# Every second weight chunk of a block compression in two single passes, with the blocks' high and low halves side by side as stationary columns

**Profile.** The page is one execution under the profiler, slowest core; times in us unless marked ns, Lnnn a source line. Parts: engine busy times, 40 slices in busy tenths (PEclk is TensorE's granted clock), DMA queues, the critical chain, the costliest instruction groups (busy, mean ns, idle before and its releaser), DMA issues.

```text
span 2237.1 us, 37145 instructions
## 1 busy us (share of the span) xinstructions
PE 2120.5 (95%) x13960; PEld 1843.9 (82%) x13960; DVE 1515.0 (68%) x2370; ACT 1195.8 (53%) x1668; POOL 301.0 (13%) x187
## 2 busy tenths in 40 slices
PE   7999999999998999999997899999989989999997
PEld 6988779999998678999765798888878568888786
DVE  6994567565995457765355668888764357888876
ACT  4575634344464644444333466676654446666665
POOL 4743201010763300110000000000000000000000
PEclk9999999999999999999998899999999898999999
DMA  4542234554543314565321358888834315888883
GB/s 173 170 138 80 85 121 153 171 188 133 188 141 114 104 48 165 177 197 179 132 94 51 130 196 283 300 312 303 287 137 155 125 48 198 276 313 303 305 298 133
DMA packets 110098, 397.44 MB, mean 178 GB/s; under 512 B 12120, under 2 KB 14304, under 8 KB 109792
## 3 DMA queue, kind: packets, MB, share of 16 engines
q1 hardware_dynamic: 108864, 394.01, 51.8%
q10 hardware_dynamic: 1056, 1.06, 0.1%
HBM read 393.96 MB, written 1.06 MB: 177 GB/s over the span
## 4 chain that ended last, share of the span: by engine, by line
PE 71%; DVE 22%; ACT 3%; issue 2%; DMA 1%; SPq 0%; DVEq 0%; ACTq 0%
PE psum L576 70%; DVE psum L1809 5%; DVE W_LO L1797 3%; DVE region L1802 3%; DMA ring<-in_weights 1%; PE psum L584 1%; DVE region L1805 1%; ACT W_HI L1300 1%; DVE SQ L1802 1%; DVE RS L1834 1%; DVE region L1809 1%; DVE HN L1809 1%; DVE X_LO L1802 0%; DVE FN_LO L1802 0%; ACT XT L1305 0%
## 5 line engine op out<-in xcount | busy, mean ns | idle before, releaser
L1300 ACT ACTIVATE W_HI<-ring 128x1024 fp32r<-128x1024 f32 x535 | 567.9, 1062 | 375.4 <-PE psum L576 256.8
L1797 DVE TENSOR_TENSOR W_LO<-ring,W_HI 128x1024 fp32r<-128x1024 f32 x435 | 533.1, 1225 | 226.7 <-ACT W_HI L1300 216.1
L2572 POOL TENSOR_TENSOR W_LO<-ring,W_HI 128x1024 fp32r<-128x1024 f32 x100 | 246.9, 2469 | 263.8 <-ACT W_HI L1300 262.5
L576 PE MATMUL psum<-X_HI,W_HI 128*128 128x256 f32 x808 | 232.9, 288 | 8.3 <-DVE W_LO L1797 6.1
L576 PE MATMUL psum<-HN_HI,W_HI 128*128 128x272 f32 (+1 forms) x800 | 236.3, 295 | 0.2 <-POOL W_LO L2572 0.2
L576 PE MATMUL psum<-HN_HI,W_LO 128*128 128x272 f32 (+1 forms) x800 | 231.0, 289 | 0.0
L576 PE MATMUL psum<-X_LO,W_HI 128*128 128x256 f32 x808 | 227.8, 282 | 0.0
L576 PE MATMUL psum<-X_HI,W_LO 128*128 128x256 f32 x808 | 227.8, 282 | 0.0
L576 PE MATMUL psum<-HN_LO,W_HI 128*128 128x272 f32 (+1 forms) x700 | 201.7, 288 | 0.0
L1309 ACT ACTIVATE region<-psum 128x272 f32<-128x272 f32 (+12 forms) x211 | 85.2, 404 | 196.0 <-PE psum L576 183.0
L1797 DVE TENSOR_TENSOR W_LO<-SQ,W_HI 128x1024 fp32r<-128x1024 f32 x128 | 156.9, 1226 | 37.1 <-ACT W_HI L1300 33.4
(11 more groups left out here) (345 smaller groups left out, 4753.6 us busy)
## 6 DMA issues: line engine op xcount, KB each, us to landing
ring<-in_weights SPq DMA_DIRECT2D x616, 512.0 KB, 4.3
SQ<-in_weights SPq DMA_DIRECT2D x128, 512.0 KB, 4.8
XT<-in_x SPq DMA_DIRECT2D x1, 1088.0 KB, 5.1
SQ<-bias_by_distance ACTq DMA_DIRECT2D x1, 1024.0 KB, 10.3
out<-XT SPq DMA_DIRECT2D x8, 128.0 KB, 1.9
CST<-in_consts SPq DMA_DIRECT2D x1, 922.5 KB, 6.9
PAR<-in_params SPq DMA_DIRECT2D x1, 572.0 KB, 8.0
GATE<-in_consts SPq DMA_DIRECT2D x1, 192.0 KB, 7.0
```

The source lines that it names most:

```text
L576: ins = nc.tensor.matmul(dst, w, x, start=start, stop=stop, skip_group_check=True)
L1300: lane(nc.scalar.activation(W_HI[:, s % SPLIT, :], ring_slot(n), ACT.Copy), split_hi)
L1797: lane(nc.vector.tensor_tensor(W_LO[:, s % SPLIT, :], ring_slot(n), W_HI[:, s % SPLIT, :].bitcast(F32), ALU.subtract), split_lo)
L2572: lane(nc.gpsimd.tensor_tensor(W_LO[:, s % SPLIT, :], ring_slot(n), W_HI[:, s % SPLIT, :].bitcast(F32), ALU.subtract), split_pool)
```

**Starting point.**

| what | value |
|---|---|
| time, median of 3 runs | 2248.86 us (2245.5 to 2249.54) |
| profiled execution, its own time | 2238.9 us |
| profiled execution, span | 2237.1 us |
| PE, PEld busy | 2120.5 us (95%), 1843.9 us (82%) |
| DVE, ACT, POOL busy | 1515.0 us (68%), 1195.8 us (53%), 301.0 us (13%) |
| mean granted TensorE clock | 0.975 of full speed |
| chain that ended last | PE 71%, DVE 22%, ACT 3%, issue 2%, DMA 1% |
| ring loads, 512 KB each | x616, median 4.3 us from issue to landing |

**Reference program.**

```python
def mixer_c(x, w_in, gate_b, cmp_pos, cmp_w1, cmp_w2, w_out, rel_bias):
    ...
    n_cmp = (S - CMP_BLOCK) // CMP_STRIDE + 1
    cidx = jnp.arange(n_cmp)[:, None] * CMP_STRIDE + jnp.arange(CMP_BLOCK)[None, :]
    ...
    def compress(t, pos, w1, w2):
        blocks = t[:, cidx] + pos[None, None, :, None, :]
        flat = blocks.transpose(0, 3, 1, 2, 4).reshape(Bn, G, n_cmp, CMP_BLOCK * E)
        return (jax.nn.gelu(flat @ w1) @ w2).astype(f32)

    k_cmp = compress(kv[:, :, 0, 0], cmp_pos[0], cmp_w1[0], cmp_w2[0])
    v_cmp = compress(kv[:, :, 0, 1], cmp_pos[1], cmp_w1[1], cmp_w2[1])
    ...   # attention over k_cmp, over selected blocks and over a window, gated and summed
```

**Modification.** For each s the blocks are kept a second time as 62 stationary columns: the rounded blocks in columns 0 to 29, two columns of ones, and the blocks' remainders in columns 32 to 61. Chunks with even c are split (ScalarE the high, GpSimd the low part) and multiplied in two single passes, W_HI and W_LO, so that one PSUM bank has high and low rows; chunks with odd c stay as they were. The rows are added by the matmul that turns them, whose moving matrix FOLD has two identities stacked; the gelu moves behind it, to the evacuation, and ScalarE copies the 62 rows before. During `compress` the engines split one even chunk ahead. In the schedule the second `c_hidden` stands before the fourth windows instead of behind. GpSimd's follower is let past its ceiling by a step of its own.

```diff
+        FOLD = at_region(30)
...
+            BLK_HALVES = [first_, sb("BLK_HALVES1", 32, 64, dtype=F32R, stack=pressed)]
...
+        pressed_halves = lambda s, c: c % 2 == 0
+        pressed_by_pool = lambda s, c: True
...
             # TensorE, compress(s, c)
                 dst, done = again("c_hidden", s)
+                if pressed_halves(s, c):
+                    w = chunk(True, by_pool=pressed_by_pool(s, c))
+                    for j in range(4):
+                        n = 4 * c + j
+                        for p, half in enumerate(w):
+                            end = n == 31 and p == 1
+                            mm(dst[:62, :256], BLK_HALVES[s][:, n, :62], half[:, 256 * j : 256 * j + 256], n + p == 0, end, done if end else None)
+                    return
                 w = chunk()
...
             # TensorE
             def c_hidden(s):
-                pe.wait_ge(sem("c_gelu"), s + 1)
+                pe.wait_ge(sem("c_pressed"), s + 1)
                 dst, done = take("c_hidden_turned", s)
                 for j in range(2):
-                    turn(dst[:, 32 * j : 32 * j + 30], CHID[:30, 2 * s, 128 * j : 128 * j + 128], 30, done if j else None)
+                    mm(dst[:, 32 * j : 32 * j + 30], CHID[:62, 2 * s, 128 * j : 128 * j + 128], FOLD[:62, :], done=done if j else None)
...
             # ScalarE; VectorE has the same compress
+            def compress(s, c):
+                follow.to(splits.marks["step", "compress", s, c][0] + 1)
+
             def c_gelu(s):
+                src = wait_bank("c_hidden", s)
+                fn(CHID[:62, 2 * s, :], src[:62, :256], ACT.Copy, sem("c_pressed"))
                 fn(RS[:1, T : T + 1], cst("eps", 0, 1, 1), ACT.Gelu_apprx_tanh)
-                src = wait_bank("c_hidden", s)
-                fn(CHID[:30, 2 * s, :], src[:30, :256], ACT.Gelu_apprx_tanh, sem("c_gelu"))
-                fn(RS[:1, T : T + 1], cst("eps", 0, 1, 1), ACT.Exp)
...
             def c_hidden(s):
...
-                fn_free(CHID[:, 2 * s + 1, :64].rearrange("p (j n) -> p j n", j=2)[:, :, :30], src, ACT.Copy, ("c_hidden_turned", s))
+                fn_free(CHID[:, 2 * s + 1, :64].rearrange("p (j n) -> p j n", j=2)[:, :, :30], src, ACT.Gelu_apprx_tanh, ("c_hidden_turned", s))
+                fn(RS[:1, T : T + 1], cst("eps", 0, 1, 1), ACT.Exp)
...
             # VectorE, blocks(s)
-                        tt(BLK[s][...], x[:, :, a : a + 15], bc(pv, [128, 16, 15]), ALU.add,
-                           sem("blocks") if (g, a) == (1, 1) else None)
+                        tt(BLK[s][...], x[:, :, a : a + 15], bc(pv, [128, 16, 15]), ALU.add)
+                lane(nc.vector.tensor_copy(BLK_HALVES[s][:, :, 0:32], cst("ones", 0, 32)[:, None, :].to_broadcast([128, 32, 32])))
+                lane(nc.vector.tensor_copy(BLK_HALVES[s][:, :, 0:30], BLK[s]))
+                tt(BLK_HALVES[s][:, :, 32:62], BLK[s], BLK_HALVES[s][:, :, 0:30].bitcast(F32), ALU.subtract, sem("blocks"))
                 if s == 0:
+                    tt(FOLD[:62, :], cst("ident", 0, 30, 62), cst("ident", 32, 30, 62), ALU.add)
...
             # GpSimd
+            def moe_done(l):
+                follow.to(splits.first["moe", l, "last"] + 1)
+                follow.ceilings.pop(0)
...
         # schedule()
-            s += [("c_gelu", 1), ("c_windows", 3), ("c_hidden", 1), ("c_compressed_turn",), ("c_blocks", 1)]
+            s += [("c_gelu", 1), ("c_hidden", 1), ("c_windows", 3), ("c_compressed_turn",), ("c_blocks", 1)]
```

More of the change, by code:

```diff
@@ L529, in build_program @@
         CHID = BC
+        FOLD = at_region(30)
+        with ExitStack() as pressed:
+            sb("unused_mixers", 4 * KT * T + 8 * 256, stack=pressed)
+            first_ = sb("BLK_HALVES0", 32, 64, dtype=F32R, stack=pressed)
+            sb("unused_mixer_region", used[0], stack=pressed)
+            BLK_HALVES = [first_, sb("BLK_HALVES1", 32, 64, dtype=F32R, stack=pressed)]
+            assert used[0] + 2048 <= size
+        pressed_halves = lambda s, c: c % 2 == 0
+        pressed_by_pool = lambda s, c: True
         def par(name, rows=128):
@@ L2476, in blocks, with compress @@
                         pv = pos[:, 32 * s + 16 * a : 32 * s + 16 * a + 16, None]
-                        tt(BLK[s][:, 16 * a : 16 * a + 16, 15 * g : 15 * g + 15], x[:, :, a : a + 15], bc(pv, [128, 16, 15]), ALU.add,
-                           sem("blocks") if (g, a) == (1, 1) else None)
+                        tt(BLK[s][:, 16 * a : 16 * a + 16, 15 * g : 15 * g + 15], x[:, :, a : a + 15], bc(pv, [128, 16, 15]), ALU.add)
+                lane(nc.vector.tensor_copy(BLK_HALVES[s][:, :, 0:32], cst("ones", 0, 32)[:, None, :].to_broadcast([128, 32, 32])))
+                lane(nc.vector.tensor_copy(BLK_HALVES[s][:, :, 0:30], BLK[s]))
+                tt(BLK_HALVES[s][:, :, 32:62], BLK[s], BLK_HALVES[s][:, :, 0:30].bitcast(F32), ALU.subtract, sem("blocks"))
                 if s == 0:
+                    tt(FOLD[:62, :], cst("ident", 0, 30, 62), cst("ident", 32, 30, 62), ALU.add)
                     lane(nc.vector.memset(PC[:, 0, :, 7:15], NEG))
+            def compress(s, c):
+                follow.to(splits.marks["step", "compress", s, c][0] + 1)
             def c_gelu(s):
-                dve.wait_ge(sem("c_gelu"), s + 1)
+                dve.wait_ge(sem("c_pressed"), s + 1)
                 free(nc.vector.memset(SM[:, 31:32], 0.0), "c_hidden", s)
```

**After the run.** New time over old: 1.0048, so close to no change.

| | before | after |
|---|---|---|
| median time | 2248.66 us (14 runs, 2238.39 to 2256.16) | 2256.7 us (14 runs, 2250.87 to 2264.55) |
| ratio to before, 95% interval | 1 | 1.0048 (1.0036 to 1.0061) |
| profiled execution: time, span | 2238.9 us, 2237.1 us | 2260.02 us, 2258.2 us |
| POOL busy, instructions | 301.0 us, 187 | 320.9 us, 195 |
| granted TensorE clock, whole span | 0.975 | 0.966 |

The kernel became slower by 0.48% (0.36 to 0.61%, or 8 to 14 us); the two medians themselves differ by 8.0 us. The forecast was 2246 us. The two profiled executions differ by 21.1 us, more than the medians do: the one of before lies near the fast end of its runs, and the two are already 4.6 us apart at 1715 us, ahead of the change. So the stage is compared by itself, from the first matmul of the gates to the matmul that follows the first three of the eight output products.

What follows compares the result with a forecast made beforehand. TensorE was taken to set the pace around the change. Matmul saving, tail gain and waits given back, -6.6 - 1.9 + 6 = -2.5 us, gave 2246 us, range 2240 to 2252 us.

Steps and rivals of the forecast that it cites:

- The step on VectorE: VectorE's extra casts and subtraction, about 6.6 us, would just fit its 7.06 us gap.
- The waits: TensorE waits about 1.5 us each before chunks 6 (first half), 0 and 2 (second), and first block product: some 6 us.
- The prediction's own way to the other side: ScalarE splits chunk 6 only after the third windows' exponentials; TensorE stands some 6 us, kernel near 2251 us; slower: chance 0.12.
- The tail: Second turn ahead of fourth windows: ScalarE evacuates hidden values before exponentials, removing most of 1.90 us before last block product.
- The 6.6 us of matmul time: In the compression, eight changed chunks save TensorE 8 x 0.83 = 6.6 us against plain f32 chunks of 1.77 us.
- The price of a changed chunk: In the compression, a chunk of eight single passes of 256 columns, starting 0.118 us apart, costs TensorE 0.94 us.

**Why the prediction was wrong.**

It held that eight chunks in single passes save TensorE 6.6 us, that the new order of the tail saves 1.9 us, and that about 6 us would be given back in waits, for a sum of -2.5 us and 2246 us. Measured were 2256.7 us against 2248.66 us, or +0.48% (0.36 to 0.61%). In the stage of the change TensorE's busy time fell by 0.8 us instead of 6.6, and its idle time rose by 12.7 us instead of 4.1.

**The main cause of the loss** is that the new splits delay what TensorE waits for, in two places: GpSimd's subtractions, behind which VectorE stands and TensorE waits for the low halves; and splits of output weights that are taken too early, in which ScalarE and VectorE stand. With GpSimd's low parts cut to 8 of 1024 columns and no output chunk split before the last compression chunk, the kernel took 0.9998 (0.9982 to 1.0015) of the time of before, with everything else of the change in place. TensorE's idle time in the stage was 6.2 us before, 18.9 us after the change and 8.3 us without the two causes.

**The step on VectorE failed.** The prediction put the added casts and subtractions at 6.6 us, into a gap of 7.06 us. The work itself is even cheaper: alone, the three new operations of a half take 0.69, 0.66 and 1.16 us, 5.0 us for both halves. But GpSimd subtracts at the same time, and VectorE lost 6.0 us to it (4.39, 2.73 and 2.21 us for what takes 2.43, 0.69 and 0.18 us when GpSimd has little to do). The page "Advanced Engine Details and Errata" of the Trainium skill says, under VectorE Performance Modes, that GpSimd and VectorE instructions in a two-port mode block each other over a shared port. The trace agrees for the cast, 2.73 against 0.69 us, though it doesn't show in which mode the cast ran; the plain additions, of which that sentence does not speak, were held as well (2.21 against 0.18 us).

**The waits** were put at 1.5 us each in four places, 6 us in all. Three of them add up to 3.5 us instead of 4.5: 1.58 us before chunk 2 of the second half, 1.87 us before the first block product and none before chunk 0 of the second half. Before chunk 6 of the first half it was 4.67 us, with VectorE late, the exponentials late, and ScalarE's high half behind them; with only 8 of 1024 columns subtracted on GpSimd this wait vanished. Its size is that of one execution: in two kernels that bounded the splits of output weights and left the low parts whole, it was 1.42 and 1.33 us, and there TensorE came later itself. The prediction's own way to the other side named 6 us at this chunk, but blamed the third windows' exponentials; it was those of the first two.

**The tail failed with its sign.** The 1.9 us gap before the last block product was to go. It went, but TensorE stood 6.15 us before the second turn, for output weights. The prediction had feared that ScalarE meets a chunk that hasn't landed, but only among the compression's own. The look-ahead checks only the furthest chunk that it may take: if that one's ring slot was held by a split chunk, it passes, although a plain chunk holds the slot of the one before it. With every second chunk split, this is so; and the added steps go one chunk further by themselves. With both bounded, the gap was 0.81 us. Even then the tail gained nothing: the 1.9 us came back as 2.62 us before the value products, where ScalarE's evacuations now end last.

**The 6.6 us of matmul time** failed too: TensorE is busy for 89.5 us in the stage against 90.3 us. The price of a changed chunk, 0.94 us, holds for passes 0.118 us apart and nothing around them. In the trace the eight took 10.8 us from their first pass to the next work, instead of 7.5: four of them took 1.03 to 1.08 us, and the two whose passes start 0.21 us apart took 1.89 and 1.76 us. Unchanged matmuls became longer as well; the 32 products of the compressed scores took 4.05 us before and 6.84 us after. The granted clock of the stage fell from 0.93 to 0.86, a mean over the two levels of 2.4 and 1.2 GHz; from 1740 to 1787 us, with TensorE idle for 11.5 of 47 us, it was 0.68. The page "TensorE: Matmul & The Clock Gate" of the Trainium skill says under What's actually happening that activity releases the throttle; the drop behind the gaps agrees with that. That the gaps alone lower the clock is not shown: without the two causes it was still 0.88, in one profile, where the first window products took 4.52 us instead of 2.83 with no wait of TensorE just ahead of them. With no compression chunk split it was 0.92. So the saving did not show even without the two delays: that kernel was no faster than the one before.

**What stays open:** how much of the loss each cause has by itself. With the low parts cut alone the kernel took 1.0032 (1.0016 to 1.0049) of the time of before, with the output weights bounded alone 1.0040 (1.0027 to 1.0053). Against the latter the 0.9998 (0.9982 to 1.0015) with both is clear, so the low parts cost about 0.4% once the output weights are bounded. Cutting the low parts takes away VectorE's standing, GpSimd's own 2.4 us between a high half and TensorE, and the later release of the ring slot all at once; the runs don't part these three. Whether the lower clock goes with the single passes themselves is open too. A kernel without short low parts that avoids the conflict in another way was not tried.

**What to carry to other kernels.**

Before work is put on an idle GpSimd, look at what VectorE does in the same microseconds: a 2.4 us subtraction there can stretch a 0.18 us operation on VectorE to 2.2 us. Where in-order engines prepare weights ahead, the bound must hold for every chunk taken, not only for the furthest; a change in which chunks are prepared moves that bound, and an engine that stands for a load holds everything behind it. Saved matmul time is not yet saved kernel time: here it was lost while what feeds TensorE had become later, and with both delays away the kernel was still no faster than before (0.9998).

**What the runs showed of the hardware that was not expected.**

VectorE's delay behind GpSimd looks like a standstill until GpSimd's instruction ends, and not like a slower rate: the cast ended 0.55 us after the subtraction, about its own 0.69 us, and the addition of 62x30 elements ended 0.04 us after the next one. The additions are plain f32 with two inputs in SBUF; the small one took 2.21 instead of 0.18 us. VectorE's instructions that read scores from PSUM kept their 0.29 us while GpSimd subtracted (from 1738.60 to 1741.44 us). In the other direction GpSimd's subtraction took 2.95 us where VectorE's subtraction of 128x960 elements ran in the same time, 2.41 us elsewhere.
